# A two-block model kernel: rows cleared in three parts, attention turned by plain transposition, a combination shared by two engines, early front weights

**Trace summary.** How to read it: one execution, slowest core, us unless ns; L and a number is a source line. 1 busy time by engine, 2 the same in 40 slices (tenths; PEclk the granted TensorE clock), 3 DMA queues, 4 the chain that set the end, 5 groups by cost and what they waited for, 6 DMA issues and landing times. The chain is left out here.

```text
span 3942.0 us, 49551 instructions
## 1 busy us (share of the span) xinstructions
PE 3568.6 (91%) x18356; PEld 2970.5 (75%) x18356; DVE 2723.3 (69%) x3083; ACT 1968.9 (50%) x2530; POOL 629.9 (16%) x625
## 2 busy tenths in 40 slices
PE   4973999999978999999999998789899989989998
PEld 2763999867757888888888885578688767877876
DVE  4764787639548999999999996876666245653323
ACT  4522443413227888888888885347322223743222
POOL 1003677300000111011101112034000012320000
PEclk8986999999989999999999999899999989999999
DMA  5335100337339999999999996610366222013322
GB/s 167 110 125 196 33 23 22 120 130 250 116 127 348 373 379 389 378 376 377 390 378 375 381 388 258 199 32 33 118 193 203 90 81 54 33 43 96 96 87 69
DMA packets 285322, 752.70 MB, mean 191 GB/s; under 512 B 35496, under 2 KB 161128, under 8 KB 232154
## 3 DMA queue, kind: packets, MB, share of 16 engines
q1 hardware_dynamic: 271788, 696.00, 49.1%
q0 software_dynamic: 8480, 36.71, 2.6%
q10 hardware_dynamic: 4896, 17.83, 1.1%
HBM read 698.97 MB, written 57.01 MB: 192 GB/s over the span
## 5 line engine op out<-in xcount | busy, mean ns | idle before, releaser
L2222 DVE TENSOR_TENSOR ex_WP_lo<-ex_W,ex_WP_hi 128x2048 fp32r<-128x2048 f32 x408 | 918.9, 2286 | 44.0 <-ACT ex_WP_hi L2146 42.7
L2146 ACT CAST ex_WP_hi<-ex_W 128x2048 fp32r<-128x2048 f32 x408 | 767.0, 1910 | 197.0 <-PE PS L73 158.1
L71 PE MATMUL PS<-ex_WP_hi,ex_xT_hi 128*128 128x512 f32 x1056 | 418.8, 397 | 11.1 <-DVE ex_xT_lo L2231 5.7
L73 PE MATMUL PS<-ex_WP_hi,ex_xT_lo 128*128 128x512 f32 x1056 | 412.5, 391 | 0.0
L72 PE MATMUL PS<-ex_WP_lo,ex_xT_hi 128*128 128x512 f32 x1056 | 412.0, 390 | 0.0
L71 PEld LDWEIGHTS PS<-ex_WP_hi,ex_xT_hi 128*128 128x128 f32 x1056 | 198.9, 188 | 64.1 <-issue 24.9
L2064 POOL COPY r_idc<-r_idx 128x1 uint32 x33 | 74.0, 2243 | 1044.7 <-PE PS L2077 1044.7
L71 PE MATMUL PS<-ex_WP_hi,ex_aT_hi 128*128 128x512 f32 x576 | 230.0, 399 | 10.1 <-DVE ex_aT_lo L2231 5.3
L73 PEld LDWEIGHTS PS<-ex_WP_hi,ex_xT_lo 128*128 128x128 f32 x1056 | 198.7, 188 | 42.4
L72 PEld LDWEIGHTS PS<-ex_WP_lo,ex_xT_hi 128*128 128x128 f32 x1056 | 199.0, 188 | 39.5
L73 PE MATMUL PS<-ex_WP_hi,ex_aT_lo 128*128 128x512 f32 x576 | 226.3, 393 | 0.0
(11 more groups left out here) (621 smaller groups left out, 8646.2 us busy)
## 6 DMA issues: line engine op xcount, KB each, us to landing
ex_W<-in_w_gate SPq DMA_DIRECT2D x136, 1024.0 KB, 7.3
ex_W<-in_w_up SPq DMA_DIRECT2D x136, 1024.0 KB, 7.7
ex_W<-in_w_down SPq DMA_DIRECT2D x136, 1024.0 KB, 8.0
ringb<-in_w_gu SPq DMA_DIRECT2D x88, 512.0 KB, 4.2
ringb<-in_w_mod SPq DMA_DIRECT2D x72, 512.0 KB, 4.6
ringa<-in_w_mod SPq DMA_DIRECT2D x56, 512.0 KB, 4.7
s_ybuf<-x_sb SPq DMA_DIRECT2D x1, 24576.0 KB, 70.7
ringb<-in_w_down SPq DMA_DIRECT2D x44, 512.0 KB, 3.5
```

The lines of the kernel that those rows point to most:

```text
L71: nc.tensor.matmul(out, lhs.hi, rhs.hi, start=start, stop=False)
L73: return nc.tensor.matmul(out, lhs.lo, rhs.hi, start=False, stop=stop)
L2146: nc.scalar.copy(WP.hi[:, c % RP], W[:, c % RAW]).then_inc(s["hi"], 1)
L2222: nc.vector.tensor_tensor(WP.lo[:, c % RP], W[:, c % RAW], WP.hi[:, c % RP].bitcast(F32), ALU.subtract).then_inc(s["lo"][c % RP], 1)
```

**Starting point.**

- median of 3 runs: 3942.84 us (3941.71 to 3943.19)
- profiled execution, its own time: 3943.99 us
- its span, first to last instruction: 3942.0 us
- mean granted TensorE clock (1 is full speed): 0.954
- busy share of the span: PE 91%, PEld 75%, DVE 69%, ACT 50%, POOL 16%
- read from and written to HBM: 698.97 MB, 57.01 MB

**Task.**

```python
# combination of the experts' rows: each token's 4 rows, weighted
out = jnp.zeros((N + 1, D), jnp.float32).at[slot_tok].add(yb.astype(jnp.float32) * slot_w[:, None])
x = x + g2 * moe_ffn(...)
# attention, e.g. axial: scores, softmax, product with values
s = jnp.einsum('bqgrd,bkgd->bgrqk', qblk, k).astype(jnp.float32) * scale
p = jax.nn.softmax(s, axis=-1).astype(v.dtype)
return jnp.einsum('bgrqk,bkgd->bqgrd', p, v)
```

**Modification.** Six edits, in the order of the program. (1) The tiles for taps and weights of `qkv_stage` are made ahead of the norms; two taps loads and the first two chunks are issued on SP at the start of stage `nc`, counted by a semaphore `early`. (2) The clearing of `ybuf` leaves `by_token_stage`; `scan_stage` issues it in three parts of 16 blocks, each behind the `E` loads of steps 0, 1 and 2. (3) `SumColumns` goes round three banks. (4) In the combination TensorE adds two of the four rows, VectorE the other two, and multiplies by the gate in SBUF. (5) In attention GpSimd scales the scores in place by the reciprocals and TensorE turns them by a plain transposition. (6) Ten operations per layer on finished columns go from GpSimd to VectorE.

```diff
 # first_half: (1)
+                W = into(m2)("qkv_W", [P, 2, KD, 2 * P])
+                taps = into(m2)("qkv_taps", [72, 2, P])
+                def begin_qkv(sp, ring):
+                    for j in range(2):
+                        sp.dma_start(taps[:, j, :], tv[72 * j:72 * j + 72, :]).then_inc(g.early, 16)
+                    for c in range(2):
+                        sp.dma_start(W[:, c], wv[:, :, c * 2 * P:(c + 1) * 2 * P]).then_inc(g.early, 16)
+                early.begin = begin_qkv
-                norm_stage(nc, g, "nc", ..., uTc, load=(g.cum[:, :, :], I["t_cum"]))
+                norm_stage(nc, g, "nc", ..., uTc, begin=early, load=(g.cum[:, :, :], I["t_cum"]))
 # scan_stage, SP: (2)
+            def clear(third):
+                at = slice(third * NBLK // CLEARS, (third + 1) * NBLK // CLEARS)
+                n = at.stop - at.start
+                sp.dma_start(ybuf.rearrange("(b p) d -> p b d", p=P)[:, at, :], g.x[:, 0:1, :].to_broadcast([P, n, D])).then_inc(g.cleared, 16)
             sp.wait_ge(g.kept, 48)
             for d in range(2):
                 sp.dma_start(spread(E, d), rows(0, d)).then_inc(s["ld"], 16)
+            clear(0)
...
                     for d in range(2):
                         sp.dma_start(spread(E, d), rows(n, d)).then_inc(s["ld"], 16)
+                    if n < CLEARS:
+                        clear(n)
 # by_token_stage, SP: (2)
-            sp.wait_ge(s["z"], 1)
-            sp.dma_start(ybuf.rearrange("(b p) d -> p b d", p=P), g.x[:, 0:1, :].to_broadcast([P, NBLK, D])).then_inc(g.cleared, 16)
 # SumColumns, PE: (3)
-                if n >= 2:
-                    pe.wait_ge(s["ylo"], n - 1)
+                if n >= 3:
+                    pe.wait_ge(s["ylo"], n - 2)
-                    ... g.PS[:, 4 + n % 2, ...
+                    ... g.PS[:, (4, 5, 7)[n % 3], ...
 # combine_stage, PK = TOPK // 2; PE, then DVE: (4)
-                for k in range(TOPK):
+                for k in range(PK):
...
-                nc.vector.tensor_tensor(acc[:, t % 2, :], sums(t).rearrange("p h n -> p (h n)"), gate[:, 1, :], ALU.mult).then_inc(s["m"], 1)
+                for k in range(PK, TOPK):
...
+                    before = acc[:, t % 2, :] if k > PK else sums(t).rearrange("p h n -> p (h n)")
+                    nc.vector.scalar_tensor_tensor(out=acc[:, t % 2, :], in0=yg[:, n % R, :], scalar=r.wk[:, t, k:k + 1], in1=before,
+                                                   op0=ALU.mult, op1=ALU.add).then_inc(s["row"], 1)
+                dve.wait_ge(s["row"], PK * (t + 1))
+                nc.vector.tensor_tensor(acc[:, t % 2, :], acc[:, t % 2, :], gate[:, 1, :], ALU.mult).then_inc(s["m"], 1)
 # attention_stage, POOL, PE, DVE: (5), (6)
-                    if n > 4:
-                        pool.wait_ge(s["tr"], n - 4)
-                    nc.gpsimd.tensor_scalar(dg[:, (n - 1) % 4], g.ident[:, :], rd[:, n - 1:n], None, ALU.mult).then_inc(s["na"], 1)
+                    nc.gpsimd.tensor_scalar(score(n - 1), score(n - 1), rd[:, n - 1:n], None, ALU.mult).then_inc(s["na"], 1)
...
-                        last = nc.tensor.matmul(g.PS[:, 3 + m % 2, k * P:(k + 1) * P], sc[:, m % 4, AT + k * P:AT + (k + 1) * P], dg[:, m % 4],
-                                                start=True, stop=True)
+                        last = nc.tensor.transpose(g.PS[:, 3 + m % 2, k * P:(k + 1) * P], sc[:, m % 4, AT + k * P:AT + (k + 1) * P], g.ident[:, :])
...
+                    nc.vector.tensor_tensor(columns(k), columns(k), rs, ALU.mult).then_inc(s["fu"], 1)
...
+                    nc.vector.tensor_tensor(hT.lo[:, k, :], columns(k), hT.hi[:, k, :].bitcast(F32), ALU.subtract)
```

More of the change, by code:

```diff
@@ L980, in split @@
                 c = m // 2
-                act.wait_ge(s["w"][c % R], 16 * (c // R + 1))
+                if c < R:
+                    act.wait_ge(g.early, 64)
+                else:
+                    act.wait_ge(s["w"][c % R], 16 * (c // R))
                 if m >= RP:
@@ L1128, in _, with scan_stage @@
                 scale(n)
-def scan_stage(nc, g, qkvT, oacc, uT, kept, sums):
+CLEARS = 3
+def scan_stage(nc, g, qkvT, oacc, uT, kept, sums, ybuf):
     STEPS = [(i, NC - 1 - i) for i in range(NC)] + [(i, 2 * NC + NT - 1 - i) for i in range(NC, NC + NT)]
@@ L1475, in _ @@
                 if i == NC:
-                    dve.wait_ge(g.cleared, 16)
+                    dve.wait_ge(g.cleared, 16 * CLEARS)
                 for b, d, h in BT:
@@ L1488, in _, with by_token_stage @@
                     turned(n)
-def by_token_stage(nc, g, qkvT, ybuf, uT, kept, sums):
-    with Stage(nc, "bt", ["tr", "act", "dve", "z", "zero"]) as st:
+def by_token_stage(nc, g, qkvT, uT, kept, sums):
+    with Stage(nc, "bt", ["tr", "act", "dve"]) as st:
         s = st.s
@@ L1669, in first_half @@
                 uTc = pair(into(m2), "uTc", [P, KD, CTX])
-                norm_stage(nc, g, "nc", C, NC, g.gain[:, 0, 1, :], g.modcol[:, 0:KD, 1], uTc, load=(g.cum[:, :, :], I["t_cum"]))
+                W = into(m2)("qkv_W", [P, 2, KD, 2 * P])
+                taps = into(m2)("qkv_taps", [72, 2, P])
+                tv = I["conv_w"][0].rearrange("a b (m p) -> (a b m) p", p=P)
+                early = Shared()
+                def begin_qkv(sp, ring):
[4 more added lines that the diff above has]
+                early.begin = begin_qkv
+                norm_stage(nc, g, "nc", C, NC, g.gain[:, 0, 1, :], g.modcol[:, 0:KD, 1], uTc, begin=early, load=(g.cum[:, :, :], I["t_cum"]))
                 norm_stage(nc, g, "nx", g.x, NT, g.gain[:, 0, 0, :], g.modcol[:, 0:KD, 0], uT)
-                qkv_stage(nc, g, I, uT, uTc, qkvT, scratch)
+                qkv_stage(nc, g, I, uT, uTc, qkvT, scratch, W, taps)
             g.S = sb("S", [P, 2 * NV, DH])
             g.ktok = sb("ktok", [P, NC + NT, NQK, P])
-            by_token_stage(nc, g, qkvT, scratch.ybuf, uT, scratch.kept, scratch.sums)
-            scan_stage(nc, g, qkvT, oacc, uT, scratch.kept, scratch.sums)
+            by_token_stage(nc, g, qkvT, uT, scratch.kept, scratch.sums)
+            scan_stage(nc, g, qkvT, oacc, uT, scratch.kept, scratch.sums, scratch.ybuf)
         gy = into(big)("gy", [P, NT, D])
@@ L1754, in common @@
     g.tables = ctx.enter_context(nc.semaphore("tables_landed"))
+    g.early = ctx.enter_context(nc.semaphore("qkv_begun"))
     g.ring = Ring(nc, ctx)
@@ L2182, in _ @@
             act.sem_inc(s["y"], 1)
-            act.wait_ge(g.cleared, 16)
+            act.wait_ge(g.cleared, 16 * CLEARS)
             hi(0, 0)
@@ L2290, in combine_stage @@
 def combine_stage(nc, g, I, r, ybuf, gate, gain, shift, dst, begin, ahead):
-    R, F, N = 8, 4, NT * TOPK
-    with Stage(nc, "cb", ["ldb", "ldg", "wp", "wf", "wt", "wft", "dg", "acc", "sum", "m", "done", "sq1", "rt1", "rs1", "fin", "sq2", "rt2", "rs2",
+    R, F, N, PK = 8, 4, NT * TOPK, TOPK // 2
+    with Stage(nc, "cb", ["row", "ldb", "ldg", "wp", "wf", "wt", "wft", "dg", "acc", "sum", "m", "done", "sq1", "rt1", "rs1", "fin", "sq2", "rt2", "rs2",
                           "xn", "tr", "full", "hia", "hid", "lo", "ah"], pool_dma=[("y", R)]) as st:
@@ L2330, in _ @@
             for n, (t, k) in enumerate(items):
-                if n >= R:
-                    pool.wait_ge(s["acc"], n - R + 1)
+                if n >= R and k < PK:
+                    pool.wait_ge(s["acc"], PK * (t - R // TOPK) + k + 1)
+                if n >= R and k >= PK:
+                    pool.wait_ge(s["row"], PK * (t - R // TOPK) + k - PK + 1)
                 nc.gpsimd.indirect_dma_start(yg[:, n % R, :], None, ybuf,
@@ L2368, in _ @@
                         last.then_inc(s["tr"], 1)
-            pe.wait_ge(s["m"], NT)
+            pe.wait_ge(s["row"], PK * (NT - 1) + 1)
             for k in range(4, KD):
```

58 lines of the change are left out of this document (26 added, 32 removed).

**Predicted.** TensorE was taken to bound attention, and decay-row loads queued behind a 24 MB clearing to delay the scan. Front -5.9, scan -59.5, banks -2.2, combination +3, attention -34: -98.6 from 3943.99 gives 3845; range 3824 to 3890.

**Effect.** Run time went down by 2.3%.

The changed kernel takes 3850.34 us (median of 4 runs, 3849.1 to 3853.74) against 3943.02 for the kernel before: a ratio of 0.9765, 95% interval 0.9753 to 0.9778, or 92.7 us less. 3845 was forecast, with 3830 to 3862 as the likeliest case's own range. The profiled execution is the longest of the four (3853.74, span 3851.9); its span is 90.1 us shorter than the one before.

The account below looks back on a forecast made before the run.

Parts of the forecast that it names:

- the likeliest case: Whole kernel: the forecast itself, 3845 us with its own range 3830 to 3862; chance 0.62.
- attention: Attention loops: plain transposition spares TensorE 24.2 us a layer, of which 17 is won; -34, bounds -48 and +10.
- the scan's start: Scan: decay-row loads issued ahead of the clearing let VectorE start at 284.0 instead of 343.73; -59.5, bounds -50 and -60.
- the combination: Combination: VectorE and ScalarE set the pace, 9.7 us a tile, 1.5 added for row fetches; +3, bounds 0 and +8.
- the front: Projections' start: weights loaded early bring the first product to about 80.6 from 86.55; -5.9, bounds -4 and -6.1.
- the banks: End of stage yb: a third bank lets TensorE fill ahead, removing 0.88 us waits; -2.2, bounds 0 and -2.6.
- 278.48 + 5.4 and the wait's end: Scan's start: first decay-row loads, issued at 278.48, land 5.4 us later, so the scan starts at 284.0.
- must be mostly fixed cost: Attention, GpSimd: the diagonal's 606 ns is mostly fixed cost, so scaling 512 columns takes 1.07 us.
- reciprocals and table loads stay: Attention loops: these remain, one reason why not all 24 us a layer of TensorE's saving is won.
- B: Attention: GpSimd's scaling costs by the column, near 2.4 us, and is the bound; -34 becomes +10, 3889; chance 0.14.
- C: Attention: VectorE becomes the bound, its ten moved operations at 2.69 us; only -5 a layer, 3869; chance 0.17.
- D: Attention: transpositions lower TensorE's granted clock to 0.50, 70 us a layer over today's, +75, 4019; chance 0.03.

Follow-up runs that it names:

- the best version: The changed kernel, but TensorE adds all four rows in the combination and attention's 128x512 reciprocals are taken in four pieces: 3841.83 us.
- the shared scaling: Against the kernel with four rows on TensorE and reciprocals in pieces, VectorE scales every third row block of 512 columns: 3846.45 us.

**Why the prediction was right, and what was off in it.**

The sum was 98.6 us and the two traces differ by 90.1. The missing 8.5 are, by the table: attention 6.7, the scan's start 1.2, 1.0 given back inside the scan, the combination 1.2; the front gave 0.3 more, and all other stretches together gave 1.3 that was not forecast, which is luck.

**The scan.** The step "278.48 + 5.4 and the wait's end" was 2.4 us short: the loads took 7.9 us with the first third issued 1.05 us behind them. Of that 1.0 came back, as the loads were issued 1.0 us sooner behind the first projection product (190.9 us instead of 191.9). Everything after it came as worked out: the second pair was issued 8.2 us behind the scan's start, wanted 29.8 behind it, and there in time. With the whole clearing in that place it wasn't.

**The front and the banks** came out within 0.4 us, the front just past its better bound (6.2 against 6.1). The picture of the banks was wrong, though: not a round every 1.3 to 1.5 us, but three parts in 2.18 us. Two gaps of 0.28 us instead of three of 0.88 make about the same sum.

**The combination** has the forecast's sign and mechanism; it cost 4.2 instead of 3, since the tile is 9.84 instead of 9.7, the first one starts 0.5 us later than worked out, and one tile is 1.4 us longer still. The 1.5 us added for the row fetches show nowhere as such: the two added operations took 1.28 to 1.29 us each. The one long operation stood beside one of GpSimd's with two SBUF inputs. And the next weights come 1.9 us later, which the forecast did not have.

**Attention** is where the forecast was too high: 13.6 us a layer instead of 17. Two terms were mis-sized. The scaling costs 1.57 us for 512 columns, not 1.07: the step "must be mostly fixed cost" failed. By the three sizes it is 0.29 us and 0.32 per 128 columns, which also gives the diagonal's 606 ns. That is worth 1.1 to 1.3 us a layer at most, by the run that scales 128 columns. And "reciprocals and table loads stay" put no price on them: beside the two reciprocals of the first layer TensorE's stops grew from 4.0 us together to 5.9, and a second one is followed by half the clock. Taking them in pieces is worth 3.1 us a layer, a part of which the kernel before would have had too (pieces in that kernel were not tried). With both out of the way the loop is 108.2 us, 17.7 below before. That this is about the 17 of the forecast is chance: the forecast left the reciprocals whole.

**The rivals.** B: its condition, a scaling near 2.4 us, did not come about, though its idea, a cost by the column, did; at 1.57 GpSimd is busy 95 of 120 us and not the bound. C: its price for the moved operations, 2.69 us, did not come about; they take 0.77 and 0.68 us (means of five each, singly 0.68 to 0.98), some of them beside GpSimd's scaling. D, the slower case: the stretch of 2600 to 2615 held 96 transpositions and one product of scores, not 97 transpositions, which changes nothing. The granted clock over the changed kernel's loops is 0.94 and 0.95 (0.95 or more was the sign), and 0.98 in the best version, whose loops hold as many transpositions:

```profile
2558.40:2669.00 110.60, 99.61 (x681) 84.12 (x680) 87.87 (x262) 87.48 (x209) 91.86 (x93) 0.98 0.08 30
```

By the Trainium skill ("TensorE: Matmul & The Clock Gate", "Part 4: PE-mode transpose") the full clock does not engage for transpose mode; this trace does not agree. What the clock lost in the changed kernel's loops it lost behind stops of TensorE: at their start (a stop of 8.5 us in the first layer) and at the reciprocals.

**What stays open.** The stretch from the Fourier stage to yb is 2.0 us shorter in the changed kernel, and 1.1 to 2.1 in the experiments; nothing in the change explains it. The pieces give 6.2 us in the loops but 1.8 and 3.7 in the medians. The profiled run of the pieces alone, which has the median time, shows where a part went: it takes 214.6 us from the experts' last product to attention, 3.4 more than the changed kernel, and that lies ahead of the pieces; why it varies so is not known. What sets the loops' length at 108 to 110 us was not found either. In the best version's first loop TensorE waits most for VectorE's split (10.1 us in 18 waits), which fits the shared scaling: more work for VectorE made the loops longer.

**What to carry to other kernels.**

A large transfer with nobody waiting for it belongs behind small loads that somebody waits for, in pieces no longer than the time until the next such load is wanted. An engine that is always busy hides the others' long single operations; whoever relieves it has to look for those next, and cut them up. Half of a job given to another engine is no gain when that engine's chain sets the pace behind it: the combination is slower for it, and so is the attention loop with the shared scaling.

**What the runs showed of the hardware.**

- GpSimd's product of a 128x512 block with a column of scalars takes 1567 ns, two and a half times a copy of the same block (615 ns).
- How much VectorE suffers from GpSimd depends on what GpSimd does. An operation with two SBUF inputs of 128x512 took 2.69 us beside GpSimd's operations with two inputs in the scan and 0.63 beside an idle GpSimd (the same four operations, in the changed kernel and in the one with a single clearing). In attention, where GpSimd scales one block by a column of scalars, such operations took 0.68 to 0.98.
- Behind TensorE's stop of 2.85 us at the second reciprocal the granted clock is 0.50 in the next 2 us, and four transpositions take 1.09 us instead of 0.60. Behind the stop of 1.44 us in the kernel before it stayed at 1.00. The changed kernel's timeline:

```profile
2650.00 1.09 PE L2781 MATMUL PS<-ident,lpj 128*128 128x128 f32 x4 [2.85 <-DVE at_pT_lo L2913]
2652.93 0.60 PE L2781 MATMUL PS<-ident,lpj 128*128 128x128 f32 x4
```
